# Moving eight of twelve modulation pieces from the first mixer block into the second block's mixer

## The chip, the cores and the metric

The kernel is one program on one core of a Trainium2 chip. The metric is the device time of one execution in microseconds (us). Engines are named as in the profile: PE (TensorE), DVE (VectorE), ACT (ScalarE), POOL (GpSimd), SP (SyncE, which only starts DMAs here).

## The reference

Two transformer blocks follow each other, on 512 rows of 1024 columns, all in float32. The first has a sparse attention beside a gated linear attention, then a mixture of 32 experts. The second scales, shifts and gates its rows by a vector `mod` that hangs only on `c`:

```
cond = jax.nn.silu(c)
mod = cond @ w_mod[l] + b_mod[l]          # (1024) @ (1024, 6144) + (6144)
shift_m, scale_m, gate_m, shift_f, scale_f, gate_f = split(mod, 6)
h = rms_norm(x, g_mix_norm[l]) * (1.0 + scale_m) + shift_m
x = x + gate_m * hybrid_mixer(h, ...)     # latent (MLA) attention and forgetting (FOX) attention
h = rms_norm(x, g_ffn_norm[l]) * (1.0 + scale_f) + shift_f
x = x + gate_f * moe_ffn(h, ...)          # 64 experts
```

`mod` has 6144 values. They are formed in twelve pieces of 512. The first four (`shift_m`, `scale_m`) are wanted by the norm at the head of the second block, the other eight only after its mixer.

## The kernel before

The kernel is a row of stages. Each is one or more `nc.Block`s: inside a block every engine has its own instruction list, the engines meet only at semaphores, and between two blocks all engines meet at a barrier. So **a block lasts as long as its longest engine**. The order on an engine is that of the code. SP starts the loads of the weights, in the order written; a wait on SP holds back all that stands behind it.

**A modulation piece** is made so. POOL takes `w_mod` in two halves of 1 MB (one half is four chunks of 128 x 512, in `junk` or in `spare`). For each chunk it multiplies by `cond` (a `tensor_scalar`) and adds to an accumulator (a `tensor_tensor`); the first chunk of a piece is only multiplied, so the first half has 4 + 3 instructions and the second 4 + 4. Then `mod_sum` on PE adds the 128 partitions by one matmul with `ones` (L508) and the bias by another (L509), ACT copies the row of 512 into `mod_row`, and a DMA stores it in `mod_scratch`. There is only one `mod_row`, so a copy waits until the row before it is stored.

**All twelve pieces** (24 halves) are made in the block of `mixers`, in the first transformer block. PE asks for sum 0 to 4 on its way through the projections `qb`/`kb` and `vb`, and for one more at the end of each of the first seven of the eight turns of the chunk loop. A turn of that loop (`for c in range(NCH)`) is on PE: eight chunk products of one row tile (L488, 128 x 512), state and scores of the linear attention (L569, L557), eight more products, then its outputs (L580, L591), and after turns 3 and 5 the turning of the normed q or k rows (L501). `mod_sum` waits for POOL (`mod_used`), and all of the loop stands behind it on PE.

**The second mixer** is, in blocks: `latents` (first projection, norms of the latents, sines), `latent_heads`, `heads_to_columns`, `attention` with the tag `mla`, `fox_heads`, `heads_to_columns`, `attention` with the tag `fox`, then `merge`. In it POOL has nothing to do. `attention` goes through 32 units (8 heads x 4 row tiles) in a pipeline: PE forms logits (L935), DVE adds the mask and takes the maximum (L991, L994), ACT takes the exponential (L973), PE turns the probabilities (L944), ACT copies them (L967), PE multiplies by the values (L954), DVE scales (L999, L1001). A unit's probabilities are turned three turns of the loop after its logits. Four warm-up matmuls (L928) stand ahead. `fox_heads` multiplies in three products for each tile, from a high and a low part of both operands (`SplitWeights`): ACT copies the high parts (L1078, L1123), DVE subtracts for the low parts (L1086, L1127).

## Time and profile before

| | us |
|---|---|
| median of three runs | 2134.12 (2125.89 to 2140.52) |
| the profiled execution's own time | 2134.22 |
| its span in the trace | 2132.4 |

The time is 1.8 us more than the span. All times in the rows below are us from the start of the span, unless marked ns. In a row of the timeline the first number is the start, the second the duration; what stands in brackets is how long the engine was idle before, and what it waited for. A matmul of float32 appears as two instructions, so x16 are eight products.

### The profile page before, as it was taken

How to read it: one execution, taken by the hardware profiler on the slowest of the kernel's cores; microseconds unless marked ns; L12 is line 12 of the kernel's file. 1: busy time of each engine (PE TensorE's matmuls, PEld its weight loads, DVE VectorE, ACT ScalarE, POOL GpSimd, SP SyncE). 2: the span in 40 equal slices, each digit the busy share in tenths (PEclk: the TensorE clock that was granted, in tenths of full speed). 3: DMA queues.
4: the chain of work that ended last, by engine and by line, in shares of the span. 5: the costliest groups of instructions: out<-in, count | busy, mean ns of one | idle time of the engine just before them, and what ended most of it. 6: DMA issues, size and time to landing. Idle time of an engine off the chain costs nothing. (4 is left out here: it accounts for less than half of the span.)

```text
span 2132.4 us, 27057 instructions
## 1 busy us (share of the span) xinstructions
PE 1923.5 (90%) x8280; PEld 1317.7 (62%) x8280; DVE 1205.1 (57%) x2222; ACT 953.1 (45%) x1620; POOL 590.4 (28%) x435
## 2 busy tenths in 40 slices
PE   7989988987999997699998988979999999999992
PEld 3533434675777664367876877557776666666661
DVE  1654503536777774246164335467777677677773
ACT  2411213524666553356264223246655555555551
POOL 4799995201232222000000000012222222222221
PEclk9698989996999999789999999989999999999996
DMA  5344332263999993211202235449999899999883
GB/s 177 119 168 138 119 118 82 78 245 126 332 336 329 326 324 113 91 50 41 79 6 79 80 118 198 150 171 343 343 336 328 320 329 337 328 328 324 319 277 99
DMA packets 120530, 437.44 MB, mean 205 GB/s; under 512 B 31920, under 2 KB 36416, under 8 KB 83328
## 3 DMA queue, kind: packets, MB, share of 16 engines
q1 hardware_dynamic: 92760, 402.69, 51.1%
q0 software_dynamic: 27648, 33.67, 7.1%
q8 instruction: 45, 0.74, 0.1%
q14 instruction: 37, 0.30, 0.0%
q10 hardware_dynamic: 40, 0.05, 0.0%
HBM read 442.51 MB, written 63.48 MB: 237 GB/s over the span
## 5 line engine op out<-in xcount | busy, mean ns | idle before, releaser
L1608 DVE TENSOR_TENSOR big_parts<-big,h_cols_parts 128x1024 fp32r<-128x1024 f32 x384 | 460.6, 1223 | 122.3 <-ACT h_cols_parts L1661 113.8
L1661 ACT ACTIVATE h_cols_parts<-big 128x1024 fp32r<-128x1024 f32 x384 | 395.3, 1057 | 90.6 <-PE bank L1569 65.9
L1598 PE MATMUL bank<-big,heads 128*128 128x512 f32 x768 | 352.8, 602 | 1.5 <-ACT heads L1669 1.5
L1872 POOL DMA_INDIRECT acc_scratch<-heads,small x96 | 158.8, 1655 | 610.3 <-DVE small L1639 375.6
L1567 PE MATMUL bank<-h_cols_parts,heads_parts 128*128 128x512 f32 x768 | 312.7, 407 | 15.3 <-DVE heads_parts L1629 15.0
L1569 PE MATMUL bank<-h_cols_parts,heads_parts 128*128 128x512 f32 x768 | 303.8, 396 | 0.0
L1568 PE MATMUL bank<-big_parts,heads_parts 128*128 128x512 f32 x768 | 302.7, 394 | 0.0
L1598 PEld LDWEIGHTS bank<-big,heads 128*128 128x128 f32 x768 | 138.3, 190 | 139.8 <-issue 137.8
L1694 ACT ACTIVATE heads<-bank 128x512 f32<-128x512 f32 x96 | 57.5, 599 | 343.7 <-DMA acc_scratch<-heads,small 268.7
L1699 POOL MEMSET heads<- 128x2048 f32 x2 | 3.6, 1806 | 644.9 <-POOLq L1186 644.9
L1567 PEld LDWEIGHTS bank<-h_cols_parts,heads_parts 128*128 128x128 f32 x768 | 147.2, 192 | 47.3 <-DVE heads_parts L1629 10.0
L488 PE MATMUL bank<-big,h_cols 128*128 128x512 f32 (+1 forms) x384 | 166.7, 590 | 0.0
L1569 PEld LDWEIGHTS bank<-h_cols_parts,heads_parts 128*128 128x128 f32 x768 | 146.3, 190 | 32.2
L1711 POOL DMA_INDIRECT heads<-h_scratch,small x96 | 117.2, 1220 | 174.3 <-DVE small L1639 153.5
L1568 PEld LDWEIGHTS bank<-big_parts,heads_parts 128*128 128x128 f32 x768 | 147.0, 191 | 28.2
L488 PEld LDWEIGHTS bank<-big,h_cols 128*128 128x128 f32 x384 | 75.4, 217 | 90.0 <-issue 89.4
L1629 DVE TENSOR_TENSOR heads_parts<-bank,heads_parts 128x512 fp32r<-128x512 f32 x192 | 123.1, 681 | 2.5 <-ACT heads_parts L1687 2.5
L1578 PE MATMUL bank<-ident,heads 128*128 128x128 f32 x768 | 105.9, 282 | 20.3 <-DMA heads<-h_scratch,small 19.8
L1578 PEld LDWEIGHTS bank<-ident,heads 128*128 128x128 f32 x768 | 98.6, 192 | 38.5 <-DMA heads<-h_scratch,small 33.7
L1102 PE MATMUL bank<-big_parts,heads_parts 128*128 128x512 f32 x288 | 115.5, 401 | 0.0
L1687 ACT ACTIVATE heads_parts<-bank 128x512 fp32r<-128x512 f32 x192 | 103.8, 597 | 9.1 <-PE bank L1578 9.1
L1637 DVE TENSOR_SCALAR small<-bank 128x1 int32<-128x1 f32 x96 | 21.1, 220 | 145.5 <-DMA acc_scratch<-heads,small 144.1
(385 smaller groups left out, 3006.9 us busy)
## 6 DMA issues: line engine op xcount, KB each, us to landing
big<-in_w_exp_down_dram SPq DMA_DIRECT2D x96, 1024.0 KB, 15.6
big<-in_w_exp_gate_dram SPq DMA_DIRECT2D x96, 1024.0 KB, 7.1
big<-in_w_exp_up_dram SPq DMA_DIRECT2D x96, 1024.0 KB, 16.3
big<-in_w_in_dram SPq DMA_DIRECT2D x13, 2048.0 KB, 8.9
junk<-in_w_mod_dram SPq DMA_DIRECT2D x12, 1024.0 KB, 5.1
spare<-in_w_mod_dram SPq DMA_DIRECT2D x12, 1024.0 KB, 5.2
big<-in_w_out_dram SPq DMA_DIRECT2D x4, 2048.0 KB, 9.6
h_scratch<-h_rows SPq DMA_DIRECT2D x8, 512.0 KB, 2.6
```

Of the source, the lines that this page charges most:

```text
L488: mm = pe.matmul(out, lhsT, rhs, start=c == 0, stop=c == len(lhs_rhs) - 1)
L1102: pe.matmul(banks[t][:, :], a_high, low, start=False, stop=False)
L1567: pe.matmul(b_au[b][:, :], x_high, gu_high[:, :, c, :], start=c == 0, stop=False)
L1568: pe.matmul(b_au[b][:, :], x_high, gu_low[q][:, :, c, :], start=False, stop=False)
L1569: mm = pe.matmul(b_au[b][:, :], x_low, gu_high[:, :, c, :], start=False, stop=c == KC - 1)
L1578: mm = pe.transpose(b_xt[half][:, P * k:P * k + P], xg[:, b, 4 * half + k::KC], K.ident[:, :])
L1598: mm = pe.matmul(b_y[half][:, :], hidt[:, b, P * j:P * j + P], dn[q][:, j, 512 * half:512 * half + 512], start=j == 0, stop=j == FH - 1)
L1608: dve.tensor_tensor(gu_low[q][:, :, part, :], gu[q][:, :, part, :], gu_high[:, :, part, :].bitcast(F32), ALU.subtract).then_inc(w_low, 1)
L1629: dve.tensor_tensor(xt_low[:, b, part], b_xt[half][:, :], xt_high[:, b, part].bitcast(F32), ALU.subtract).then_inc(xt_low_ready, 1)
L1661: act.activation(gu_high[:, :, part, :], gu[q][:, :, part, :], ACT.Copy).then_inc(w_high, 1)
L1711: pool.indirect_dma_start(out=xg[:, b, :], out_offset=None, in_=K.h_dram, in_offset=bass.IndirectOffsetOnAxis(idx[:, q:q + 1], 0), bounds_ ...
L1872: return pool.indirect_dma_start(out=K.acc_dram, out_offset=bass.IndirectOffsetOnAxis(at, 0), in_=rows, in_offset=None, bounds_check=S - 1 ...
```

## The change

Eight of the twelve pieces leave the `mixers` block. A class `LaterRows` (K.rows2) makes them in the second mixer with the same instructions: POOL takes 3 halves in `latents`, 2 in `latent_heads`, 4 in the `mla` attention and 7 in `fox_heads`. There are six accumulators now (four in `keep_mask`, two in `gain`), so POOL can run ahead of the sums. The sums are asked for in the attentions: two in `mla` (at turns 0 and 4 of its loop), six in `fox` (at turns 0, 4, ..., 20), each with its copy by ACT at the same turn and a store by SP. Both attentions have two warm-up matmuls fewer. `cond` gets a place of its own, since `small` is used again in between.

```diff
@@ in setup and mixers @@
-    K.cond = K.small[:, 16:16 + KC]
+    K.cond = K.cond_cols[:, :]
-            mod_sum()
             pe.wait_ge(ops_ready, 1)
...
-                if c < 7:
-                    mod_sum(loop_bank())
...
-                if c < 7:
-                    copy_until(f"mod{c + 5}")
+                if c in (3, 5):
+                    copy_until(f"pair{(c - 3) // 2}3")
...
-            for k in range(2 * MODS):
+            for k in range(2 * NORM_MODS):
...
@@ in attention @@
-            for _ in range(WARM_UP):
+            for _ in range(WARM_UP - 2 if rows else WARM_UP):
...
             for i in range(N + 5):
+                if i in sum_units:
+                    rows.sum(pe)
...
             for i in range(N + 3):
+                if i in sum_units:
+                    rows.copy(act)
...
             for place, src, arrived in loads:
                 sp.dma_start(place, src).then_inc(arrived, 16)
+            if rows:
+                rows.load(sp, halves)
+                rows.store(sp, sums)
...
+class LaterRows:
+    def load(self, sp, count):
+        for n in range(self.n_loaded, self.n_loaded + count):
+            j, half = self.half(n)
+            if n >= 2:
+                sp.wait_ge(self.used, n - 1)
+            sp.dma_start(self.w[n % 2], self.w_mod[:, MOD * j:MOD * j + MOD].rearrange("(p c) n -> p c n", p=P)
+                         [:, KC // 2 * half:KC // 2 * half + KC // 2, :]).then_inc(self.arrived[n % 2], 16)
...
+    def copy(self, act):
+        K, n = self.K, self.n_copied
+        act.wait_ge(K.products, self.at[n])
+        if n:
+            act.wait_ge(self.stored, 16 * n)
+        act.activation(K.mod_row[0:1, :], K.bank[7][0:1, :], ACT.Copy).then_inc(self.copied, 1)
...
+    def store(self, sp, count):
+        for n in range(self.n_stored, self.n_stored + count):
+            j = NORM_MODS + n
+            sp.wait_ge(self.copied, n + 1)
+            sp.dma_start(K.mod_dram[MOD * j:MOD * j + MOD].unsqueeze(0), K.mod_row[0:1, :]).then_inc(self.stored, 16)
...
@@ in latent_heads, on SP @@
-            load_jobs(K, sp, 2)
+            load_jobs(K, sp, 1)
+            K.rows2.load(sp, 2)
+            load_jobs(K, sp, 1)
```

The POOL list of `mixers` loops over 8 halves in place of 24. In `attention` the three loops that the diff shows are those of PE, of ACT and of SP. In `fox_heads` SP's three weight loads each have two loads of halves behind them, as the one in `latent_heads` has.

**PE in the chunk loop of the first mixer.** The end of turn 0 and the start of turn 1. Before, a sum with its wait for POOL stands between them:

```order
L580 MATMUL bank<-big,gain 64x128 [waits gla_masked]
L580 MATMUL bank<-big,gain 64x128 x3
L508 MATMUL bank<-h_rows,ones 1x512 [waits mix_copied,mod_parts_used]
L509 MATMUL bank<-shift,ident 1x512
L488 MATMUL bank<-big,h_cols 128x512 [waits mix_copied]
L488 MATMUL bank<-big,h_cols 128x512 x7
```

Now:

```order
L580 MATMUL bank<-big,gain 64x128 [waits gla_masked]
L580 MATMUL bank<-big,gain 64x128 x3
L489 MATMUL bank<-big,h_cols 128x512 [waits mix_copied]
L489 MATMUL bank<-big,h_cols 128x512 x7
L569 MATMUL bank<-big,heads 64x128 [waits gla_state]
```

The sum and its wait are gone, here and at the six other turns; so is the sum ahead of the loop.

**SP in the `mla` attention.** Before, its list for this block is empty (two branches). Now it is this, where `junk` and `spare` are the places of the halves and `mod_row` that of a finished row:

```order
L1000 UNCONDITIONAL_BRANCH [waits barrier_Pool_Activation_PE_DVE_SP_release]
L1916 DMA junk<-in_w_mod_dram 128x4x512 [waits mod2_halves_used]
L1916 DMA spare<-in_w_mod_dram 128x4x512 [waits mod2_halves_used]
L1916 DMA junk<-in_w_mod_dram 128x4x512 [waits mod2_halves_used]
L1916 DMA spare<-in_w_mod_dram 128x4x512 [waits mod2_halves_used]
L1967 DMA mod_scratch<-mod_row 1x512 [waits mod2_row_copied] x2
L915 UNCONDITIONAL_BRANCH [waits mod2_row_stored]
```

Both stores stand behind four loads, each with a wait for POOL.

**ACT at the head of the `mla` attention.** Before:

```order
L958 UNCONDITIONAL_BRANCH [waits barrier_Pool_Activation_PE_DVE_SP_release]
L973 ACT_TABLE_LOAD
L973 ACTIVATE big,small<-big,small 128x128 [waits mla_max_ready]
L973 ACTIVATE big,small<-big,small 128x256 [waits mla_max_ready]
L973 ACTIVATE big,small<-big,small 128x384 [waits mla_max_ready]
```

Now:

```order
L1959 ACTIVATE mod_row<-bank 1x512 [waits products_ready]
L969 ACT_TABLE_LOAD
L969 ACTIVATE big,small<-big,small 128x128 [waits mla_max_ready]
L969 ACTIVATE big,small<-big,small 128x256 [waits mla_max_ready]
L969 ACTIVATE big,small<-big,small 128x384 [waits mla_max_ready]
L963 ACTIVATE big<-bank 128x128 [waits products_ready]
L969 ACTIVATE big,small<-big,small 128x512 [waits mla_max_ready]
L1959 ACTIVATE mod_row<-bank 1x512 [waits mod2_row_stored,products_ready]
L963 ACTIVATE big<-bank 128x256 [waits products_ready]
```

One copy of a row now stands first, and a second ahead of the turned probabilities of unit 1; the second waits for a store.

## Rows read from the trace of the kernel before

**Rows 1.** The page: busy time of each engine, whole span.
```profile
PE 1923.5 (90%) x8280; PEld 1317.7 (62%) x8280; DVE 1205.1 (57%) x2222; ACT 953.1 (45%) x1620; POOL 590.4 (28%) x435
```

**Rows 2.** Windows: stretch, length; PE, PEld, DVE, ACT, POOL busy (count); clock; DMA share, GB/s.
```profile
96.70:109.00 12.30, 12.30 (x30) 4.55 (x29) 11.96 (x14) 3.70 (x4) 11.75 (x6) 1.00 0.25 85
...
165.00:343.50 178.50, 165.07 (x550) 71.61 (x548) 58.49 (x119) 31.85 (x50) 153.67 (x106) 0.89 0.38 130
875.70:916.20 40.50, 32.74 (x96) 19.93 (x96) 9.10 (x30) 12.40 (x20) 0.00 (x0) 0.79 0.04 5
945.90:994.90 49.00, 47.77 (x312) 37.97 (x312) 31.77 (x162) 32.84 (x98) 0.00 (x0) 1.00 0.01 2
994.90:1064.80 69.90, 67.14 (x288) 55.16 (x288) 20.80 (x35) 24.17 (x44) 0.00 (x0) 0.98 0.26 91
```

**Rows 3.** Timeline of PE in the first mixer.
```profile
159.19 1.02 PE L508 MATMUL bank<-h_rows,ones 128*1 128x512 f32 x2 [3.53 <-POOL h_rows L845]
...
165.00 9.95 PE L488 MATMUL bank<-big,h_cols 128*128 128x512 f32 x16
...
185.68 7.13 PE L488 MATMUL bank<-big,h_cols 128*128 128x512 f32 x16
...
201.48 0.65 PE L591 MATMUL bank<-shift,heads 64*64 64x128 f32 x5
204.71 1.76 PE L508 MATMUL bank<-h_rows,ones 128*1 128x512 f32 x2 [2.57 <-POOL h_rows L845]
...
250.09 1.09 PE L501 MATMUL bank<-ident,big 128*128 128x128 f32 x8
...
252.87 1.02 PE L508 MATMUL bank<-h_rows,ones 128*1 128x512 f32 x2 [0.29 <-ACT heads L637]
...
254.76 7.13 PE L488 MATMUL bank<-big,h_cols 128*128 128x512 f32 x16
```

**Rows 4.** Timeline of POOL: the two halves of one piece, and the next piece's start.
```profile
136.51 1.57 POOL L842 TENSOR_SCALAR h_rows<-junk,small 128x512 f32<-128x512 f32 x1
...
147.20 1.56 POOL L842 TENSOR_SCALAR spare<-spare,small 128x512 f32<-128x512 f32 x1
...
159.24 1.57 POOL L842 TENSOR_SCALAR h_rows<-junk,small 128x512 f32<-128x512 f32 x1
```

**Rows 5.** Timeline of SP in `latents`.
```profile
878.28 0.43 SPq L2005 DMA_DIRECT2D small<-in_positions_dram  x1
```

**Rows 6.** Timeline of ACT in the second mixer.
```profile
915.15 0.60 ACT L1955 ACTIVATE heads<-bank 128x512 f32<-128x512 f32 x1 [0.26 <-PE bank L1930]
...
936.68 0.38 ACT L2066 ACTIVATE heads<-bank 128x256 f32<-128x256 f32 x1
...
953.55 0.36 ACT L967 ACTIVATE big<-bank 128x256 f32<-128x256 f32 x1
```

**Rows 7.** DMA issues: size of each, median us from issue to landing.
```profile
junk<-in_w_mod_dram SPq DMA_DIRECT2D x12, 1024.0 KB, 5.1
...
gain<-in_gla_gate_w_dram SPq DMA_DIRECT2D x1, 16.0 KB, 6.8
...
small<-in_b_forget_dram SPq DMA_DIRECT2D x1, 4.0 KB, 3.2
```

**Rows 8.** Timeline of DVE: a large addition with POOL at work, and one without.
```profile
103.82 2.19 DVE L800 TENSOR_TENSOR heads<-heads 128x1024 f32<-128x1024 f32 x1
...
866.16 1.22 DVE L378 TENSOR_TENSOR h_rows<-h_rows,shift 128x1024 f32<-128x1024 f32 x1
```

**Rows 9.** Timeline of POOL beside large operations of DVE.
```profile
96.74 2.54 POOL L842 TENSOR_SCALAR spare<-spare,small 128x512 f32<-128x512 f32 x1
...
109.03 1.57 POOL L842 TENSOR_SCALAR spare<-spare,small 128x512 f32<-128x512 f32 x1
```

**Rows 10.** Groups of DVE in `fox_heads`.
```profile
L1086 DVE TENSOR_TENSOR big_parts<-big,big_parts 128x512 fp32r<-128x512 f32 x24 | 16.2, 688 | 27.7 <-ACT big_parts L1078 27.7
L1127 DVE TENSOR_TENSOR heads_parts<-h_cols,heads_parts 128x512 fp32r<-128x512 f32 x8 | 5.5, 683 | 0.0
```

More of the change, by code:

```diff
@@ L131, in build_program @@
         K.half_pi = sb("half_pi", 1)
+        K.cond_cols = sb("cond", KC)
         K.bank = [ctx.enter_context(nc.psum_tensor(f"bank{i}", [P, 512], F32)) for i in range(8)]
@@ L687, in _ @@
             act.wait_ge(taken, len(copies))
-            act.wait_ge(mod_out, 16 * MODS)
+            act.wait_ge(mod_out, 16 * NORM_MODS)
         @block.vector
@@ L874, in _ @@
             load_jobs(K, sp, 1)
-            load_mod(4, 9)
+            load_mod(4, 2 * NORM_MODS)
             sp.wait_ge(K.bias_out, 16)
             sp.dma_start(K.bias_dram, bcast(K.bias_once, P)).then_inc(K.bias_spread, 16)
-            load_mod(9, 11)
-            load_jobs(K, sp, 1)
-            load_mod(11, 15)
-            load_jobs(K, sp, 1)
-            load_mod(15, 18)
-            load_jobs(K, sp, 1)
-            load_mod(18, 21)
-            load_jobs(K, sp, 1)
-            load_mod(21, 2 * MODS)
+            load_jobs(K, sp, 2)
             sp.wait_ge(K.bias_spread, 16)
+            sp.wait_ge(mod_used, 2 * NORM_MODS)
             for half, place in enumerate((K.junk.rearrange("p b d -> p (b d)"), K.spare[:, :])):
-                sp.wait_ge(mod_used, 2 * MODS)
                 flat = bass.AP(K.bias_dram.tensor, P - 1 + 4 * half * BIAS_COLS, [[HEADS * BIAS_COLS - 1, P], [BIAS_COLS, 4], [1, S]])
                 sp.dma_start(place.rearrange("p (h s) -> p h s", h=4), flat).then_inc(K.bias_in, 16)
-            load_jobs(K, sp, 1)
+            load_jobs(K, sp, 3)
 TOPK = 128
@@ L897, with attention @@
 MODS = 6 * D // MOD
+NORM_MODS = 2 * D // MOD
 EXP_LIMIT = 80.0
-def attention(K, tag, dim, out_col, bias=None, keep=None, loads=(), heads=None, rest=None):
+def attention(K, tag, dim, out_col, bias=None, keep=None, loads=(), heads=None, rest=None, rows=None, sums=0, halves=0):
     nc = K.nc
@@ L922, in attention @@
     at_s, at_t, at_o = [], [], []
+    sum_units = [4 * n for n in range(sums)]
     with nc.Block(no_gpsimd_drain=True) as block:
@@ L1007, in _ @@
                 sp.dma_start(place, src).then_inc(arrived, 16)
+            if rows:
+                rows.load(sp, halves)
+                rows.store(sp, sums)
         @block.gpsimd
         def _(pool):
+            if rows:
+                rows.work(pool, halves)
             if bias is None:
@@ L1909, in latents, with _ @@
     at = []
+    K.rows2 = LaterRows(K)
     with nc.Block(no_gpsimd_drain=True) as block:
+        @block.gpsimd
+        def _(pool):
+            K.rows2.work(pool, 3)
         @block.tensor
@@ L2006, in _ @@
                          allow_slow_non_contiguous=True).then_inc(vec_in, 16)
+            K.rows2.load_bias(sp)
+            K.rows2.load(sp, 4)
 PI_PARTS = (6.28125, 0.0019352436065673828, 6.357301884918343e-08)
@@ L2078, in _ @@
             step(dve.tensor_copy(q_rows[:, :, :, 80:96], tmp[3]))
+        @block.gpsimd
+        def _(pool):
+            K.rows2.work(pool, 2)
         @block.sync
         def _(sp):
-            load_jobs(K, sp, 2)
+            load_jobs(K, sp, 1)
+            K.rows2.load(sp, 2)
+            load_jobs(K, sp, 1)
 def heads_to_columns(K, tag, dim):
@@ L2119, in latent_attention @@
     heads_to_columns(K, "mla_turn", 96)
-    attention(K, "mla", 96, 0)
+    attention(K, "mla", 96, 0, rows=K.rows2, sums=2, halves=4)
 def fox_heads(K):
@@ L2172, in _ @@
             weights.low(dve, 2)
+        @block.gpsimd
+        def _(pool):
+            K.rows2.work(pool, 7)
         @block.sync
         def _(sp):
-            load_jobs(K, sp, 3)
+            load_jobs(K, sp, 1)
+            K.rows2.load(sp, 2)
+            load_jobs(K, sp, 1)
+            K.rows2.load(sp, 2)
+            load_jobs(K, sp, 1)
+            K.rows2.load(sp, 2)
 def fox_attention(K):
@@ L2183, in fox_attention @@
     K.router_w = chunked(K.small[:, 1408:1408 + 64 * KC], KC, 64)
-    attention(K, "fox", 66, 512, loads=[(K.router_w, row_blocks(K.I, "w_router_2", 0, 64), K.router_in)])
+    attention(K, "fox", 66, 512, rows=K.rows2, sums=6, loads=[(K.router_w, row_blocks(K.I, "w_router_2", 0, 64), K.router_in)])
 def merge(K):
```

53 lines of the change are left out of this document (added).

## The prediction

> **What bounds the kernel now.** I read first the busy times of the page: PE is busy for 90% of the span and POOL for 28% [rows 1]. The end of the span tells nothing of this change, so I went by the stages that it touches: first the windows, then in each stage the timeline of the engine that others wait for.
>
> In the chunk loop of the first mixer (165 to 343.5) POOL is busy for 154 of 178.5 us and PE stops for it [rows 2]: the timeline of PE shows a sum (L508) that waited 2.57 us for POOL [rows 3]. POOL's own timeline gives its beat: the first half of a piece takes 147.20 - 136.51 = 10.7 us, the second 159.24 - 147.20 = 12.0, a piece 22.7 [rows 4]. PE alone would go faster: turn 1 of the loop ran with no wait and at full clock from 185.68 to 202.13, 16.45 us [rows 3]. So **POOL bounds this loop**. In the second mixer POOL does nothing [rows 2], but each block ends only when all engines are there, so POOL's halves are free just as far as a block is longer than they are.
>
> **The first mixer: -47 us.** PE is free at 159.19 - 3.53 = 155.7 and starts the loop at 165.0, with the fifth sum and its wait between [rows 3]. Without them (3.5 of wait and at least 1.9 of sum) it starts at about 159.6. Then eight turns of 16.45 and two turnings of rows at 252.87 - 250.09 = 2.8: 159.6 + 131.6 + 5.6 = 296.8 in place of 343.5. That includes time that PE loses after its waits: the first eight products of a turn took 7.13 us at full clock and 9.95 at 165.0 [rows 3], and the granted clock of the loop is 0.89 [rows 2]. DVE is busy for 58 us of the loop and ACT for 32 [rows 2], far under 131. The weights' loads no longer stand behind loads of halves. Bounds: -50 if the clock is full throughout, -43 if it falls once or twice (2.8 each).
>
> **`latents`: +3.** SP starts the halves behind its five small loads and the bias: the last of the five ends at 878.7 [rows 5], so the first half starts at about 879.2, lands 5.1 later [rows 7], and POOL works from 884.3 for 10.7 + 12.0 + 10.7 = 33.4 us, to 917.7. The block ended at 915.15 + 0.60 = 915.75 [rows 6]. That is +2; one more for what DVE and POOL do to each other (below), since the block's tail is a chain of short DVE operations. Bounds +1 and +5.
>
> **`latent_heads`: +3.5.** POOL has 12.0 + 10.7 = 22.7 us; the block went from 916.2 to 936.68 + 0.38 = 937.06 [rows 2, 6], 20.9 us. +1.8, and as much again for the rotation on DVE beside it. Bounds +2 and +5.
>
> **The `mla` attention: +35.5.** Here the change adds a wait. ACT's second copy of a row (turn 4 of the loop) waits until the first row is stored, since there is one `mod_row`. The store is on SP, behind four loads; the fourth waits until POOL has used the half before the last of that place. Counted through: 3 halves are worked in `latents`, 2 in `latent_heads`; in this block POOL works on the 6th to the 9th, and the fourth load wants the 8th done, the third of this block. So: block start 945.9, 12.0 + 10.7 + 12.0 = 34.8 us of POOL to 980.7, the load issued, the store behind it. A small transfer behind two of 1 MB landed after 6.8 us, a small one alone after 3.2, a half after 5.1 [rows 7]; I take 6 for the store behind one half: 986.7, and 0.6 for the copy. In the trace ACT comes to that point at 953.55 [rows 6]. ACT is 33.8 us late, and behind it stand all the exponentials and copies of the remaining units: PE has logits for two or three units more, then waits for ACT, and DVE for PE. Nothing hides it. After so long a pause PE begins at the low clock; I add 1.7. The POOL work itself (45.5 us) is over before the lengthened block is. Bounds: 32, if the store lands 3.2 us after its issue, and 38.
>
> **`fox_heads`: +17.** Seven halves, four of them second ones: 4 x 12.0 + 3 x 10.7 = 80.2 us, in a block of 69.9 [rows 2]. So +10.3, if nothing disturbs POOL. But DVE subtracts 24 + 8 times, 21.7 us in all, with both inputs in SBUF [rows 10]. What that does to POOL is seen in the first mixer: beside DVE's large operations three multiplications and three additions took 109.03 - 96.74 = 12.3 us, in place of 9.0 by the rate of rows 4 (four pairs in 12.0), and one multiplication 2.54 in place of 1.57 [rows 4, 9]. DVE loses too: 2.19 us for an addition that takes 1.22 with POOL idle [rows 8]. DVE was busy for 11.96 of those 12.3 us [rows 2], so POOL lost 3.3 / 12 = 0.28 us for each busy us of DVE. Lengthened itself, DVE's 21.7 us become some 25, and POOL's loss 6.9. Together 87.1 - 70.1 = 17. The halves' loads now stand between weight loads of 2 MB on SP; I followed them by 5 us for 1 MB and twice that for 2 MB, and they come within about 1 us of need. Bounds: +10.3, and +32 if POOL stood still for all of DVE's 21.7 us.
>
> The last bound is what a rule would make of it. The Trainium skill (SBUF — State Buffer, § Who interferes with whom) says that GpSimd shares a pair of SBUF ports with VectorE as an exclusive lock: against a VectorE operation with two SBUF inputs, the one that starts second stands still until the other is done. The rows agree that both get longer; but POOL lost 3.3 us beside 12 of DVE, less than a full stop. By the rule the sum would be +36.5, by the rows +21.5.
>
> **The `fox` attention: +9.5.** PE is busy throughout the attentions (the `mla` one: 47.77 of 49.0) [rows 2], so a sum adds its whole length, 254.76 - 252.87 = 1.9 us at full clock [rows 3]. Six are 11.4, less two warm-up matmuls of the same 512 columns, 0.95 each. The waits of ACT for stores here are short: four units (6 us or more) lie between two copies, a store lands in some 3, and no load stands ahead of it. In `mla` the two sums are against two warm-ups or in the shadow of the stall. Bounds +6, if some of it falls in gaps, and +12.
>
> **The sum.** -47 + 3 + 3.5 + 35.5 + 17 + 9.5 = +21.5. The span goes from 2132.4 to 2153.9, the time from 2134.22 to 2156. The profiled execution stands at the median of the three runs (2134.12), so this is +1.0% on that. All stages outside of these keep their times: the experts' loops wait for none of the moved work.
>
> **Rivals.**
> *The stall in `mla` is not there* (the store is not held, or ACT has slack for it). Then the block is longer by at most 1: -47 + 3 + 3.5 + 1 + 17 + 9.5 = -13, **2121 us**, faster than before. It decides from an ACT wait under 14 us (35.5 - 21.5). For it speaks nothing in the order of SP; I give it 0.07.
> *POOL stands still whenever DVE works on two SBUF inputs.* `fox_heads` costs 32 in place of 17 and `latent_heads` 4 more: +40.5, **2175 us**. For it: 2.54 against 1.57 [rows 4, 9], an increase about as long as a DVE operation. Against: the additions of POOL around it are hardly longer, by the total. 0.12. (This is the lock of the Trainium skill's page SBUF — State Buffer, § Who interferes with whom, at its full price.)
> *The loop of the first mixer finds another bound*: the norms of the q and k rows on DVE, or a weight load, take POOL's place and half of the gain is lost: +45, **2179 us**. Against it DVE's 58 us in 178 [rows 2]. 0.06.
> *The forecast's own case*, 2140 to 2169 by the bounds of its terms taken together, not all at one end: 0.75.
>
> **How the numbers follow.** A measurement of this kernel tells about 1% (21 us) from no change. The forecast lies on that edge, at +21.5 us: its own case gives 0.38 to slower by over 1% and 0.37 to within 1%. The second and third rival are slower (0.18). The first is within 1%, or with a smaller cost of `fox_heads` faster (0.02 of its 0.07, and 0.02 for a sum of small misses). Slower 0.56, within 1% 0.40, faster 0.04. The range takes in the forecast's case and the second rival's lower part: 2137 to 2175.
>
> **What the changed profile would show.** Turns of the chunk loop at 16.5 us with no wait for POOL, and POOL idle after the fourth piece; ACT's L1959 in the `mla` attention idle for about 33 us for a store, with PE idle as long and then at the low clock; `latents`, `latent_heads` and `fox_heads` each ended by POOL, the last some 87 us long; turns of the `fox` loop longer by 1.9 us every fourth. The prediction is wrong if the store lands early, if POOL's halves are slowed by DVE much more or less than 0.3 us per us, or if PE's clock does not recover in the first mixer.

## The result, and the profile after

The changed kernel takes **2155.87 us** (median of five runs, 2149.51 to 2165.98), against 2134.12 before: a ratio of 1.0117 (95% interval 1.0090 to 1.0144). The ratios here and below are estimated from the single runs, without those more than 1.5% above the fastest of their kernel (experiment 7 alone has such), so they differ a little from the quotients of the medians. The forecast was 2156, with a range of 2137 to 2175; whether the kernel is slower by over 1% the interval leaves open. Its profiled execution took 2155.87 us, with a span of 2154.1.

The page of the changed kernel, busy times over the whole span; they answer to [rows 1] and differ from them by less than 2% on each engine:

```profile
PE 1908.0 (89%) x8272; PEld 1318.0 (61%) x8272; DVE 1217.6 (57%) x2222; ACT 954.2 (44%) x1620; POOL 600.2 (28%) x435
```

Where the time went can't be read from these sums. The windows tell it (columns as in [rows 2]). They are, in order: the chunk loop of the first mixer, `latents`, the first `heads_to_columns`, the `mla` attention, `fox_heads`, the second `heads_to_columns`, the `fox` attention:

```profile
157.50:292.80 135.30, 134.22 (x525) 65.79 (x520) 55.58 (x119) 27.09 (x43) 5.26 (x4) 1.00 0.22 77
823.00:867.10 44.10, 33.23 (x96) 20.15 (x97) 11.99 (x30) 12.40 (x20) 31.66 (x22) 0.77 0.31 101
891.90:902.90 11.00, 9.72 (x64) 9.28 (x64) 5.49 (x8) 4.75 (x8) 0.00 (x0) 0.76 0.01 1
902.90:989.50 86.60, 56.19 (x316) 42.07 (x316) 31.71 (x160) 33.62 (x99) 42.66 (x30) 0.78 0.15 49
989.50:1078.10 88.60, 67.18 (x288) 55.12 (x288) 30.75 (x36) 24.51 (x44) 83.30 (x53) 0.88 0.41 142
1078.10:1088.20 10.10, 8.80 (x64) 7.98 (x64) 5.49 (x8) 4.74 (x8) 0.00 (x0) 0.83 0.01 2
1088.30:1147.20 58.90, 58.18 (x332) 38.53 (x332) 31.98 (x160) 35.73 (x102) 0.00 (x0) 1.00 0.02 6
```

The chunk loop is at the full clock and PE is busy for all of it. The `mla` attention has nearly the same instructions on PE and ACT as before (two sums and two copies more, two warm-up matmuls fewer) and is 38 us longer. In `fox_heads` POOL is busy nearly to the end.

The timeline of PE in turn 1 of the chunk loop, and the first line of the waits on PE in the loop (in us: total, times, longest):

```profile
173.51 7.13 PE L489 MATMUL bank<-big,h_cols 128*128 128x512 f32 x16
...
181.38 7.13 PE L489 MATMUL bank<-big,h_cols 128*128 128x512 f32 x16
...
189.90 2.41 PE L489 MATMUL bank<-big,h_cols 128*128 128x512 f32 x5
PE bank L489 <- ACT heads L635: 0.6, 2, 0.3
```

A turn takes 16.4 us, and no wait for POOL is left.

The `mla` attention. First its longest waits, by who waited and for whom, then SP's timeline, then the two copies of rows on ACT:

```profile
ACT mod_row L1959 <- DMA mod_scratch<-mod_row: 31.2, 1, 31.2
...
PE bank L938 <- ACT big L963: 29.6, 1, 29.6
902.95 0.37 SPq L1916 DMA_DIRECT2D junk<-in_w_mod_dram  x1
914.96 0.37 SPq L1916 DMA_DIRECT2D spare<-in_w_mod_dram  x1
925.63 0.37 SPq L1916 DMA_DIRECT2D junk<-in_w_mod_dram  x1
937.64 0.37 SPq L1916 DMA_DIRECT2D spare<-in_w_mod_dram  x1
938.06 5.24 SPq L1967 DMA_DIRECT2D mod_scratch<-mod_row  x2
906.88 0.59 ACT L1959 ACTIVATE mod_row<-bank 1x512 f32<-1x512 f32 x1 [4.99 <-PE bank L1951]
...
942.43 0.59 ACT L1959 ACTIVATE mod_row<-bank 1x512 f32<-1x512 f32 x1 [31.20 <-DMA mod_scratch<-mod_row]
```

The row was ready at 907.5. Its store left SP at 938.06, right behind the fourth load, which was held until POOL had used a third half of this block, 12.0 + 10.7 + 12.0 us after its start. ACT waited for the store, and PE for ACT.

Where POOL ends a block, PE stands still ahead of the next. Here are the last work of POOL in `fox_heads` and the first of PE behind it, and behind `latent_heads`:

```profile
1076.47 1.26 POOL L1935 TENSOR_TENSOR keep_mask<-keep_mask,spare 128x512 f32<-128x512 f32 x1
1078.17 2.10 PE L2199 MATMUL bank<-ident,big 128*66 128x128 f32 x9 [19.11 <-PEq L2237]
891.98 1.27 PE L2199 MATMUL bank<-ident,big 128*96 128x128 f32 x5 [6.04 <-PEq L2128]
```

The lengths of the stages, from start to start in the profiled executions. The last two columns are of experiment 8 (halves spread, stores first) and 6 (first mixer alone), below.

| stage | before | after | experiment 8 | experiment 6 |
|---|---|---|---|---|
| start of the first attention | 347.69 | 296.95 | 294.68 | 296.95 |
| start of `latents` | 875.72 | 822.98 | 823.66 | 827.12 |
| `latents` | 40.56 | 44.15 | 39.71 | 40.74 |
| `latent_heads` | 21.29 | 24.85 | 20.87 | 18.63 |
| `heads_to_columns` | 8.46 | 11.01 | 8.46 | 8.47 |
| `mla` attention | 48.5 | 86.7 | 49.4 | 48.5 |
| `fox_heads` | 70.5 | 88.5 | 71.5 | 70.3 |
| `heads_to_columns` | 8.48 | 10.12 | 8.48 | 8.47 |
| `fox` attention | 48.57 | 58.98 | 60.9 | 48.6 |
| `merge` to the end | 1010.3 | 1006.8 | 1006.4 | 1007.4 |

### The profile page after: what moved, and what is told of

Its sections match the earlier page's. It is cut to its first block and busy times, and to the rows that moved or that the text cites. A ratio compares the mean times of both kernels' runs of the same rounds, so it can differ in the third digit from the quotient of the medians.

```text
span 2154.1 us, 27043 instructions
## 1 busy us (share of the span) xinstructions
PE 1908.0 (89%) x8272; PEld 1318.0 (61%) x8272; DVE 1217.6 (57%) x2222; ACT 954.2 (44%) x1620; POOL 600.2 (28%) x435
## 5 line engine op out<-in xcount | busy, mean ns | idle before, releaser
L489 PE MATMUL bank<-big,h_cols 128*128 128x512 f32 (+1 forms) x384 | 154.7, 556 | 0.6 <-ACT heads L635 0.6
```

What stands on the lines that cost most here:

```text
L489: mm = pe.matmul(out, lhsT, rhs, start=c == 0, stop=c == len(lhs_rhs) - 1)
```

## Experiments

Before each stands what was expected, as it was written ahead of the run. Each kernel ran on one chip, with runs of the kernel before on the same chip beside it (their medians are 2130.86 to 2133.64 us), and the ratio is to those. The chips are not the same for all experiments, so kernels of different experiments are best compared by their distance to the kernel before. The diffs are shortened, and calls are shown with the numbers that their arguments have.

**1. The stores early in the `mla` attention.**

```diff
-                rows.load(sp, 4)
-                rows.store(sp, 2)
+                rows.load(sp, 1)
+                rows.store(sp, 2)
+                rows.load(sp, 3)
```

> Only the order on SP in the mla attention changes: one load of a half, then the two stores of rows, then the other three loads (before: four loads, then the stores). POOL has the same halves in the same blocks. My theory: the block is 38 us longer only because the second copy of ACT waits for a store that stands behind the fourth load. Then that wait falls from 31 us to 0 to 2 us, the block comes back to within 3 us of the 48.5 us that it had in the kernel before (PE begins at the full clock or nearly), and the whole is 34 to 38 us shorter than the changed kernel: about 2119 us, which is 15 us faster than the kernel before. One price in it: the last halves of this block are loaded later; POOL has 45.5 us of work in a block of 49 and may end it, up to 3 us late. Rival A: the four halves of POOL and their loads lengthen the block by themselves (POOL against DVE in SBUF). Then ACT no longer waits for a store but the block stays 20 us or more longer, 2140 to 2156 us. Rival B: ACT's wait only moves to another thing behind SP's loads; no change, 2156 us.

Measured: 2122.48 us, ratio 0.9958 (0.9937 to 0.9978); the changed kernel's is 1.0117, so 34 us are gone. The second copy on ACT, and the windows of the `mla` attention and of `fox_heads`:

```profile
910.36 0.59 ACT L1959 ACTIVATE mod_row<-bank 1x512 f32<-1x512 f32 x1 [0.35 <-PE bank L1951]
901.80:952.80 51.00, 50.24 (x316) 37.55 (x316) 31.61 (x160) 33.74 (x99) 42.75 (x30) 1.00 0.26 84
952.90:1039.60 86.70, 68.10 (x288) 55.80 (x288) 29.35 (x36) 24.51 (x44) 81.53 (x53) 0.88 0.41 146
```

ACT waits for no store. The `mla` block has the same 42.75 us of POOL and is 51 us long, at the full clock. Both rivals fall: POOL's work beside the attention costs next to nothing, and the place of two small stores on one queue costs 36 us in this block (86.7 against 51.2).

**2. A second place for a row.** SP's order stays, and ACT copies to two places in turn.

```diff
+    def row(self, n):
+        return self.K.shift[0:1, MOD:2 * MOD] if n % 2 else self.K.mod_row[0:1, :]
...
-            act.wait_ge(self.stored, 16 * n)
-        act.activation(K.mod_row[0:1, :], ...)
+            if n > 1:
+                act.wait_ge(self.stored, 16 * (n - 1))
+        act.activation(self.row(n), ...)
...
+            if n:
+                sp.wait_ge(self.stored, 16 * n)
```

> The changed kernel with a second place for a finished row: rows are copied to the two places in turn, so a copy waits for the store before the last one only. SP's order in the mla attention stays (four loads, then the stores). My theory: the wait in the mla attention is there because one mod_row and the order on SP come together; taking away either is enough. Then the block is as short as with the stores early or 1 to 2 us shorter, as its loads aren't held up: 49 to 51 us in place of 86.6, and the whole 2120 us, range 2115 to 2124. Rival A: ACT's second copy would be held by something else behind SP's loads: 2150 us or more.

Measured: 2121.02 us, ratio 0.9956 (0.9936 to 0.9976). The window of the `mla` attention:

```profile
905.30:956.40 51.10, 50.27 (x316) 37.60 (x316) 31.63 (x160) 33.74 (x99) 42.77 (x30) 1.00 0.26 84
```

The same 51.1 us as in experiment 1, with the stores behind the four loads (the first left SP at 940.46). So the stall needed both, the order on SP and the single `mod_row`; taking away either is enough.

**3. Five halves in `fox_heads` in place of seven,** the last two in the `fox` attention.

```diff
-            K.rows2.work(pool, 7)
+            K.rows2.work(pool, 5)
```

> Only POOL's share in fox_heads changes: five halves there and the last two in the fox attention (with the last load, ahead of the stores). The stall in the mla attention stays as it is. My theory: fox_heads is 18 us longer because POOL's seven halves (88 us) outlast the rest of the block (70 us), and the heads_to_columns behind it is 1.7 us longer because PE stood still for 19 us ahead of it and starts at a lower clock. With five halves, POOL has about 65 us, less than the block; both go: 19 us less than the changed kernel, about 2137 us. The two halves in the fox attention cost nothing to 2 us. Rival A: the loads of the halves between the weights' loads, or DVE slowed by POOL, are what lengthens fox_heads. Then PE or DVE ends the block and it stays 8 us or more longer: 2145 us or more. Rival B: POOL's work disturbs the fox attention, where DVE is busy for two thirds of the time, by 5 us or more: 2142 us.

Measured: 2138.08 us, ratio 1.0024 (1.0007 to 1.0041), 20 us less than the changed kernel. The windows of `fox_heads` and of the `fox` attention:

```profile
990.80:1061.20 70.40, 67.18 (x288) 55.12 (x288) 30.74 (x36) 24.49 (x44) 61.98 (x38) 0.98 0.47 164
1069.80:1128.70 58.90, 58.17 (x332) 38.52 (x332) 31.99 (x160) 35.77 (x102) 21.41 (x15) 1.00 0.07 24
```

`fox_heads` is back at its old 70 us with the loads still there and DVE still busy for 30.7 us: DVE's lengthening is hidden, POOL's overhang was all of the cost. The turning of heads behind it took 8.48 us, as before. The two halves in the `fox` attention cost nothing (58.97 us against 58.98).

**4. POOL short.**

```diff
-            for c in range(KC // 2):
-                ...
+            cond = K.cond[:, KC // 2 * half:KC // 2 * half + 1]
+            ins = pool.tensor_scalar(acc, w[:, 0, :], cond, None, ALU.mult)
```

> Left out: of each half of the eight later pieces only the first multiplication is computed, the other multiplications and all additions of POOL are not, so these rows of modulation are incomplete. All loads, sums, copies, stores and waits stay. This takes away POOL's time (1.6 us for a half in place of 10.7 or 12.0) and keeps the traffic. My theory: latents, latent_heads, fox_heads and the two turnings of heads come back to their lengths of the kernel before (29 us in all); the wait in the mla attention falls from 31 us to about 7, since the store still stands behind four loads, which now follow each other at the pace of the transfers; the fox attention keeps its 10 us. In all 2098 us, range 2092 to 2105. Rival A: the loads of the halves, not POOL, lengthen latents and fox_heads: those two stay 10 us or more longer together. Rival B: the low clock in the second mixer is not caused by PE's pauses: the turnings of heads stay 4 us longer together though the pauses are gone.

Measured: 2100.43 us, ratio 0.9862 (0.9828 to 0.9895). The windows of `latents`, the `mla` attention and `fox_heads`, and ACT's second copy:

```profile
820.90:860.60 39.70, 31.88 (x96) 19.65 (x97) 9.11 (x30) 12.41 (x20) 4.70 (x3) 0.80 0.33 112
890.00:953.50 63.50, 56.70 (x316) 42.38 (x316) 31.71 (x160) 33.67 (x99) 6.20 (x4) 0.87 0.20 67
953.50:1024.70 71.20, 67.89 (x288) 55.66 (x288) 22.15 (x36) 24.52 (x44) 11.79 (x7) 0.95 0.49 177
905.71 0.59 ACT L1952 ACTIVATE mod_row<-bank 1x512 f32<-1x512 f32 x1 [7.54 <-DMA mod_scratch<-mod_row]
```

With all loads in place, `latents` and `fox_heads` are within 1 us of before and both turnings of heads took 8.5 us: the costs were POOL's time, and the turnings' extra time was that of PE's pauses. ACT's wait was 7.54 us, as expected, but the `mla` block was 15 us longer than before: PE stood still for 5.95 us, the two sums cost 2.6 as in experiment 1, and the other 6.5 are PE's low clock behind the pause (0.87 over the block).

**5. The first mixer's gain taken apart.** The kernel before, POOL short for the eight later pieces:

```diff
-                for c in range(KC // 2):
+                for c in range(KC // 2 if j < 4 else 1):
...
-                    if c < KC // 2 - 1:
+                    if j < 4 and c < KC // 2 - 1:
```

> The kernel before with one edit: for the eight later pieces POOL computes only one multiplication of each half; the other multiplications and the additions are left out, so those rows are incomplete. All loads, sums, copies and stores stay in the first mixer. This splits the gain of the first mixer into POOL's pace and the sums. My theory: POOL bound the loop. Now PE does: the loop loses the waits and the low clock that follows them, but keeps eight sums of 1.9 us. It ends some 35 us earlier than before (51 measured for the move of the pieces, less 15 for the sums), and all else stays: 2099 us, range 2095 to 2104. Rival A: half of the gain of the move came from the sums and their place in PE's order, or from the traffic of the halves; then the loop ends at most 20 us earlier: 2113 us or more. Rival B: POOL's multiplications and additions slowed DVE and through it PE in turns without a sum: then more than 42 us, 2092 or less.

Measured: 2104.86 us, ratio 0.9859 (0.9827 to 0.9890). PE's sums at the ends of turns 0 and 1, and the window of the loop:

```profile
175.56 1.02 PE L508 MATMUL bank<-h_rows,ones 128*1 128x512 f32 x2
193.84 1.02 PE L508 MATMUL bank<-h_rows,ones 128*1 128x512 f32 x2
159.60:308.20 148.60, 147.48 (x551) 67.01 (x548) 56.67 (x119) 31.90 (x50) 32.65 (x21) 1.00 0.41 144
```

A turn is 18.28 us, 1.9 more than without a sum, and the clock is full. The first attention starts at 312.31, 35.4 us earlier than before: that is POOL's part of the 50.7 (its waits, and the low clock behind them), and the sums are the other 15. The whole came out 6 us above the expectation and just out of its range; in the profiled execution, the slowest of the four, the part from `merge` to the end took 1019.8 us, in place of 1003 to 1011 in the others, with no work of this change in it. Why is open.

**6. The first mixer alone.** No later pieces at all (no `load`, `work` or `sum` of `rows2`; the stores stay, all in `latents`).

> The part of the change in the first mixer alone: the eight later pieces are left out altogether (no halves loaded, no work of POOL, no sums; their rows are stored from the last finished row, so the output is not that of the reference), warm-up matmuls as in the kernel before. It measures what the move could bring at most. My theory: the changed kernel less what was measured in the second mixer; 51 us less in the first mixer, nothing else: 2083 us, range 2078 to 2088. It also says what the second mixer costs in the best version with all twelve pieces (about 8 us). Rival A: a part of the 51 us is paid back later by a lower clock in the rest of the program: 2095 us or more.

Measured: 2077.85 us, ratio 0.9743 (0.9710 to 0.9775), 53 us less than the kernel before beside it, and just under the expected 2078 to 2088. The first attention starts 50.7 us earlier. This is what the move could bring at most, and nothing of it is paid back elsewhere (last column of the table).

**7. The halves spread over five blocks.**

```diff
 latents:        work(pool, 3) -> 2     latent_heads: work(pool, 2) -> 1
 mla attention:  4 halves; sum at turn 0; SP: load 1, store 1, load 3
 fox_heads:      work(pool, 7) -> 5   (SP's loads of halves move likewise)
 fox attention:  4 halves; sums at turns 0, 4, 8, 12, 16, 24, 34
                 SP: load 2, store 2, load 1, store 1, load 1, store 4
```

> The halves spread so that no block is ended by POOL: two in latents, one in latent_heads, four in the mla attention, five in fox_heads, four in the fox attention; the sums at turn 0 of the mla attention and at turns 0, 4, 8, 12, 16, 24 and 34 of the fox attention; stores ahead of loads where a copy waits for them. My theory: all costs of the second mixer but the sums themselves go. The costs measured in the changed kernel are 3.6 (latents), 3.6 and 2.6 (latent_heads and the turning after it), 38 (mla attention), 18 and 1.7 (fox_heads and the turning after it), 10.4 (fox attention, six sums). Left are the sums in the fox attention, some 12 us, and the 51 to 53 us gained in the first mixer: 2134 - 51 + 12 = 2095 us, range 2090 to 2103. Rival A: POOL beside DVE slows DVE in the attentions, where DVE is busy for two thirds of the time, and each of the eight halves there costs 2 us or more: 2112 us or more. Rival B: the costs were not of these blocks but of the whole second block (throttled clock): 2125 us or more.

> The spread kernel once more, unchanged, to see how often its slow fox attention comes: six runs had 2116 to 2125 four times and 2091 and 2101 once each. My theory (a pause of 2.8 us whose effect on the clock hangs on its moment): again two groups, near 2093 and near 2118, more of the second. Rival: the six times were a matter of that chip; now one group, whichever.

Measured: 2118.05 us (ratio 0.9882, 0.9832 to 0.9931) and again 2112.73 us (0.9936, 0.9890 to 0.9983). The first six runs lay at 2091, 2101, 2116, 2120, 2120 and 2125, the other eight at 2100 to 2107 four times and at 2118 to 2132 four times. So the expected 2095 came nearly in some runs and was missed by 20 us or more in others. The mean granted clock of the runs goes with it: 0.946 to 0.948 in the six under 2108 us, 0.936 to 0.940 in the eight above 2116. Two traces show both kinds. The first (2119.67 us): ACT's fifth copy, PE behind it, and the windows of the `fox` attention ahead of the pause, in it and behind it:

```profile
1056.99 0.59 ACT L1959 ACTIVATE mod_row<-bank 1x512 f32<-1x512 f32 x1 [5.84 <-DMA mod_scratch<-mod_row]
1057.98 0.63 PE L938 MATMUL bank<-ident,big 128*128 128x128 f32 x4 [2.82 <-ACT big L963]
1022.00:1055.00 33.00, 32.92 (x160) 18.46 (x160) 16.02 (x80) 17.11 (x49) 24.01 (x17) 1.00 0.35 116
1055.00:1058.00 3.00, 0.18 (x2) 0.05 (x1) 0.81 (x5) 1.01 (x3) 2.82 (x3) 1.00 0.58 223
1058.00:1109.70 51.70, 51.01 (x176) 36.34 (x176) 15.34 (x76) 17.96 (x52) 15.90 (x12) 0.51 0.00 1
```

The second (2100.21 us), PE behind the same copy and the window behind it:

```profile
1061.47 0.63 PE L938 MATMUL bank<-ident,big 128*128 128x128 f32 x4 [1.47 <-ACT big L963]
1061.50:1089.40 27.90, 27.24 (x176) 20.15 (x176) 15.16 (x76) 17.56 (x52) 15.85 (x12) 1.00 0.01 2
```

The same 176 instructions took 51.7 us in one and 27.9 in the other. ACT's wait is the trap of the `mla` attention once more: I had left a store behind the load that waits for POOL. PE stood still for 2.82 us; 1.2 us after it began again the granted clock fell to 0.50, and PE, though busy throughout, had it for the 50 us that were left of the block.

**8. The stores ahead of those loads** in the `fox` attention too.

```diff
-  SP: load 2, store 2, load 1, store 1, load 1, store 4
+  SP: load 2, store 3, load 1, store 2, load 1, store 2
```

> The spread kernel with one edit: in the fox attention each store of a row stands on SP ahead of the load that waits for POOL (two loads, three stores, load, two stores, load, two stores; before: two loads, two stores, load, store, load, four stores). In the spread kernel's trace ACT waited 5.8 us for the fifth copy, since its store chain stood behind the last load; PE stood still for 2.8 us, and then worked at a granted clock of 0.50 from 1058 to 1110, the end of the block. My theory: that one short pause of PE brought the low clock, and it explains why that kernel's times lie at 2091 and 2101 in two runs and at 2116 to 2125 in four. Without the pause PE stays at the full clock and every run is at 2088 to 2096, median 2092. Rival A: the low clock comes from the load on the chip (POOL, DVE, DMA and PE at once in that block), not from the pause: then the fox attention still falls to 0.50 in most runs and the median stays at 2112 to 2122.

Measured: **2091.17 us** (2087.17 to 2103.05), ratio 0.9814 (0.9785 to 0.9843), the fastest kernel with all twelve pieces, 40 us under the kernel before. Not every run was within the expected 2088 to 2096: one of the six took 2103.05, without a trace. The window of the same stretch, now with 177 instructions:

```profile
1055.00:1082.90 27.90, 27.20 (x177) 20.12 (x175) 15.95 (x80) 16.97 (x49) 18.01 (x13) 1.00 0.11 38
```

POOL does the same work in the block and the clock stays full: rival A falls, the load on the chip alone doesn't bring the low clock here. Against the first mixer alone the second mixer costs some 13 us, 12.4 of it in the `fox` attention, with its seven sums (the expectation of experiment 6 had 8).

**9. Pauses of another kind.** Two kernels with sums crowded in the middle of the `fox` attention, so that the copies wait for the stores' own time.

```diff
-  sums at turns 0, 4, 8, 12, 16, 24, 34
+  sums at turns 0, 12, 13, 14, 15, 24, 34   (POOL working beside it)
+  SP: load 2, store 1, load 1, store 4, load 1, store 2
```

> The spread kernel, with the sums of the fox attention at turns 0, 12, 13, 14, 15, 24 and 34 and no load ahead of the four stores in the middle: the copies of turns 13 to 15 each wait for the store of the one before, about 2 us each, so ACT comes 5 to 6 us behind and PE stands still for 1 to 4 us in the middle of the block, as in the spread kernel, but for another reason (the stores' own time, no load ahead of them); POOL works beside it. My theory: any such short pause of PE in this block can leave it at the low clock for the rest of the block. Then the profile shows a granted clock of 0.50 for 20 us or more behind the pause, or the times fall into two groups, about 2094 and about 2120. Rival: the pause has nothing to do with it; the clock stays at 1.00 in this block, or falls for 5 to 15 us, as it did behind the 30 us pause in the mla attention, and all times are at 2090 to 2104.

```diff
-  sums at turns 0, 4, 8, 12, 16, 20
+  sums at turns 0, 12, 13, 14, 15, 16       (on experiment 1; POOL idle)
```

> The kernel with the stores early, with the six sums of the fox attention at turns 0, 12, 13, 14, 15 and 16. POOL has no work and no half is loaded in that block. ACT comes 7 us behind by the stores' own time, PE stands still for 3 to 5 us. My theory: the low clock follows the pause also with POOL and the DMAs quiet: 0.50 for 20 us or more in the profile, or times in two groups, about 2122 and about 2148. Rival A: it takes the load of POOL and DMA as well; then the clock falls only for a few us and all times are at 2120 to 2132.

Measured: 2096.05 us (ratio 0.9825, 0.9793 to 0.9857) and 2120.88 us (0.9944, 0.9923 to 0.9964), each in one group. They tell less than they were meant to: ACT waited 3.2 us for a store in the first and for none in the second, and PE paused for 0.9 us in the first and not at all in the second. What follows is only that such crowding is harmless.

A pause with POOL idle stands in the trace of experiment 4. In its `mla` attention PE stood still for 5.95 us and began again at 906.71. The window behind:

```profile
906.70:919.70 13.00, 12.99 (x47) 10.61 (x48) 4.32 (x21) 6.33 (x20) 0.00 (x0) 0.50 0.01 1
```

POOL did nothing in it and the DMAs next to nothing, and the clock was at 0.50 all the same. So the low clock behind a pause comes without POOL's work too. Whether it can last 50 us without it stays open.

**10. A longer pause.** The spread kernel with the fifth sum two turns earlier.

```diff
-  sums at turns 0, 4, 8, 12, 16, 24, 34
+  sums at turns 0, 4, 8, 12, 14, 24, 34
```

> The spread kernel with one sum of the fox attention at turn 14 in place of 16, all else the same. Its copy waits for the same store behind the last load, so ACT waits some 3 us longer. Two traces of the spread kernel differ in this place: PE stood still for 2.82 us and then had the granted clock at 0.50 to the end of the block; or it stood still for 1.47 us and kept 1.00 (that run took 2100 us). My theory: the length of the pause decides, and the times in two groups come from a wait that lies between. With the sum two turns earlier the pause is 4 to 7 us in every run; then every run has the low clock behind it, 20 to 50 us of it: times of 2115 to 2130, one group, none under 2108. Rival: a longer pause is answered as the 30 us one in the mla attention, by 12 us of low clock: 2100 to 2108. Second rival: the pause does not matter; times in the same two groups as the spread kernel's, some near 2093 to 2101.

Measured: 2123.82 us (2104.48 to 2132.06), ratio 0.9946 (0.9921 to 0.9971). PE behind the pause, and the two windows behind it:

```profile
1053.77 0.66 PE L938 MATMUL bank<-ident,big 128*128 128x128 f32 x2 [4.15 <-ACT big L963]
1053.80:1073.00 19.20, 19.20 (x67) 15.13 (x68) 6.33 (x31) 8.12 (x26) 15.62 (x12) 0.50 0.00 1
1073.00:1095.50 22.50, 21.81 (x129) 15.02 (x127) 10.94 (x55) 11.59 (x32) 0.00 (x0) 0.92 0.01 2
```

The pause is 4.15 us. No run is under 2104 now, where the spread kernel had 5 of 14 under 2103. But there are two groups again: four at 2104 to 2111, eight at 2123 to 2132. The profiled one, of the first, had the low clock for 23 us (to 1076.7). The eight slower ones have no trace; their mean granted clock is 0.931 to 0.936, that of the other four 0.942 to 0.944. So the pause brings the low clock: in the traces of this block pauses of 0.9 and 1.47 us were not followed by it, those of 2.82 and 4.15 were. How long it then stays is not set by the pause: at the head of `fox_heads` PE stands still for 2.97 us in every kernel here, the one before too, and the full clock is back 3 to 6 us after it begins again. It differs from one execution to the next as well, and what decides it stays open. My "one group" and "none under 2108" were wrong.

## Why the prediction was right, and where it missed

The time was right within 1 us. Five of the six terms were right within 2.7 us, and that is the forecast's merit. That the sum came so near is luck: 3.7 us that the first mixer gained beyond the forecast and 5.5 us outside of the change stand against 4.2 us that were forgotten and 5.3 in the other five terms; the runs of either kernel differ by 15 us or more among themselves.

| term | forecast | measured |
|---|---|---|
| first mixer | -47 | -50.7 |
| `latents` | +3 | +3.6 |
| `latent_heads` | +3.5 | +3.6 |
| `mla` attention | +35.5 | +38.2 |
| `fox_heads` | +17 | +18.0 |
| `fox` attention | +9.5 | +10.4 |
| the two `heads_to_columns` | 0 | +4.2 |
| all else | 0 | -5.5 |
| span | +21.5 | +21.7 |

**"POOL bounds this loop": right, and mis-sized by 3.7 us,** just outside the bound of 50. The loop began at 157.55, not at 159.6: I took away the sum at 1.9 us and its wait. But the clock fell at 160.5, in the middle of the sum, and what stands between it and the loop ran at the low clock too. The turning there, before and after:

```profile
161.64 1.97 PE L501 MATMUL bank<-ident,heads 128*128 128x128 f32 x8
155.25 1.04 PE L502 MATMUL bank<-ident,heads 128*128 128x128 f32 x8
```

The two turnings in the loop took 4.1 us more, not 5.6, and a turn 16.39, not 16.45. Experiment 5 shows the parts: 35.4 us were POOL's, 15 the sums'.

**The `mla` stall: right in mechanism, two sizes off.** By the forecast's count POOL ends the third half 34.8 us into the block and the store goes behind it: it was 34.7 (902.95 to 937.64). The store landed 4.4 us after its issue, not 6. The restart was the term that failed: from the copy to the end of the block it took 41.0 us before and 46.6 after, 5.6 in place of my 1.7, for which I had no row. Two windows behind the pause, which ended at 943.4:

```profile
950.00:955.00 5.00, 5.00 (x19) 4.00 (x19) 1.83 (x9) 1.20 (x5) 0.00 (x0) 0.50 0.01 3
955.00:960.00 5.00, 5.00 (x35) 4.24 (x35) 3.15 (x18) 3.43 (x11) 0.00 (x0) 0.97 0.01 2
```

The clock was at 0.50 to about 955, 12 us after PE began again, and in those 5 us PE did about half of what it did in the next 5. Experiments 1 and 2 show the cause twice over.

**`fox_heads`: right in mechanism and size, with two errors in its working that nearly cancel.** POOL's seven halves took 88.0 us, forecast 87.1; without disturbance they would be 80.2. But DVE's 21.7 us of subtractions became 31.4, not 25, and POOL lost 7.8 / 31.4 = 0.25 us for each of them, not 0.28. (The block's length before stands in the forecast once as 69.9 and once as 70.1; 69.9 is that of the row.) Experiment 3 shows that the overhang is the whole cost. How POOL and DVE disturb each other can be read at the head of the block, first POOL, then DVE:

```profile
991.39 1.59 POOL L1935 TENSOR_TENSOR gain<-gain,spare 128x512 f32<-128x512 f32 x1
993.08 2.40 POOL L1932 TENSOR_SCALAR spare<-spare,cond 128x512 f32<-128x512 f32 x1
995.57 1.33 POOL L1935 TENSOR_TENSOR gain<-gain,spare 128x512 f32<-128x512 f32 x1
991.14 0.68 DVE L1088 TENSOR_TENSOR big_parts<-big,big_parts 128x512 fp32r<-128x512 f32 x1
991.74 1.79 DVE L1129 TENSOR_TENSOR heads_parts<-h_cols,heads_parts 128x512 fp32r<-128x512 f32 x1
993.45 0.68 DVE L1088 TENSOR_TENSOR big_parts<-big,big_parts 128x512 fp32r<-128x512 f32 x1
994.05 1.09 DVE L1129 TENSOR_TENSOR heads_parts<-h_cols,heads_parts 128x512 fp32r<-128x512 f32 x1
```

A subtraction of 0.68 us that begins inside POOL's addition takes 1.79, about the rest of that addition and its own time; POOL's multiplication behind it takes 2.40 in place of 1.56, longer by about one subtraction. Neither stands still for all of the other's work, and that is why the second rival was wrong (POOL still for all of DVE's time, +32 us): POOL lost 7.8 us beside 21.7 of DVE's own work. The Trainium skill (SBUF — State Buffer, § Who interferes with whom) calls it an exclusive lock, in which one of the two stands still for the other's whole instruction. These rows agree in part: the subtraction that began inside POOL's addition waited for about its end. But the subtraction at 994.05 ended at 995.14, inside POOL's multiplication (993.08 to 995.48), after 1.09 us in place of 0.68. So POOL did not hold DVE off for the whole multiplication. In the rows shown no instruction lost more than 1.1 us, about one instruction of the other. In the attentions the halves took their 12.0 and 10.7 us, also in experiment 1, where DVE was busy for 31.61 of 51.0 us.

**`latents`, `latent_heads`: right,** within 0.6 us. In `latents` this is made of two small misses: POOL began 10.1 us into the block, not 8.6, and its 33.4 us became 33.6, not 34.4. **The `fox` attention: right;** with six sums it took 58.98 us whether POOL worked beside it or not.

**"All stages outside of these keep their times": this step failed.** The two `heads_to_columns` took 2.6 and 1.6 us more, since each starts behind a block that POOL ends, after PE has stood still for 6.0 and 19.1 us, and then has a clock of 0.76 and 0.83 in place of full. In the kernels in which POOL ended neither block (4, 7 and 8) both took 8.5 us. The forecast counted a low clock behind the `mla` stall and forgot it behind these. The -5.5 are 2.0 between the first attention and `latents` and 3.5 from `merge` to the end; between executions these parts differ as much without any change in them (1003 to 1020 us from `merge` on), so I take them for spread.

**The rivals.** The case without a stall in `mla` was put at 2121 us with a turning point at a wait of 14 us. ACT's wait was 31. Experiments 1 and 2 made that case: 2122 and 2121 us (11 and 10 under the kernel before beside them, forecast 13). The third rival, another bound of the first mixer's loop, falls with the full clock and the 16.39 us of its turns.

## What to carry to other kernels

A queue that issues in order passes every wait on: before a small store goes behind a load that waits for a slow engine, ask who waits for the store. Here moving two stores ahead of loads gave 34 us in one place, and moving two more gave 19 to 24 in another (39.7 us under the kernel before beside it, against 15.6 and 20.4). When work is spread under other engines' work, fill each block only as far as it is longer than the work, and count a pause of PE at its length plus what PE loses at the low clock behind it, in the next block too.

## What the runs showed of the hardware

- A short pause of PE can cost far more than itself. In the `fox` attention pauses of 0.9 and 1.47 us left the granted clock at 1.00; one of 2.82 us was followed by 50 us at 0.50 up to the end of the block (+24 us, with PE busy throughout), one of 4.15 us by 23. In `mla` it was 13 behind a pause of 5.95 us with POOL idle (experiment 4), and 12 behind one of 29.6; at the head of `fox_heads`, behind 2.97 us, 3 to 6. The length of the low stretch doesn't follow the length of the pause, and what sets it is open.
- One kernel can so have two groups of times 20 us apart. A median of few runs then says little; the runs' mean granted clocks, and the traces of one run from each group, told where the time went.
- POOL beside DVE costs both of them where DVE's two inputs are in SBUF (in `fox_heads` eight subtractions went from 683 to 1386 ns on the mean and the other 24 from 688 to 870, and POOL's multiplication beside them from 1.56 to 2.40 us), and neither in the attentions.
